# Expert weights streamed as slices of whole rows instead of 512-column blocks

### Which function is being tuned?

```python
for e in range(N_EXPERTS):                     # 32 experts
    gu = t @ w_gate_up[e] + b_gate_up[e]       # [256,1024] @ [1024,2048]
    gate = jnp.minimum(gu[:, ::2], SWIGLU_LIMIT)
    up = jnp.clip(gu[:, 1::2], -SWIGLU_LIMIT, SWIGLU_LIMIT)
    act = (up + 1.0) * gate * jax.nn.sigmoid(gate * SWIGLU_ALPHA)
    y = act @ w_down[e] + b_down[e]            # [256,1024] @ [1024,1024]
    out = out + combine[:, e:e + 1] * y.astype(jnp.float32)
```

### Which lines change?

A chunk is now a slice of the contraction in whole rows. A gate/up chunk is 2 blocks of 128 rows by all 2048 columns, so each partition gets 2 runs of 8 KB; a down chunk is 4 blocks by all 1024 columns, 4 runs of 4 KB. Bytes, chunk size, ring depth and the number of matmuls per job stay. Each slice adds to all four banks of gate and up (two of down), so that all four are complete only in the last slice; within it the banks are finished one after the other, 8 matmuls each. Two of the four banks are those that the gather writes. The scatters of the previous job's down product come after the first and the second slice of the next job, so that after the last job four scatter products and four additions follow, instead of two and two.

```diff
+GU_BANKS = 2 * D // CH
+DN_BANKS = D // CH
+ROWS_GU, ROWS_DN = 2, 4
+GU_SLICES, DN_SLICES = KB // ROWS_GU, KB // ROWS_DN
+JOB_CHUNKS = 2 * (GU_SLICES + DN_SLICES)
...
-        GU = bank[0:2]
+        GU = bank[6:8] + bank[0:2]
         Y = bank[2:4]
         Z = bank[4:6]
         XG = bank[6:8]
...
-        def chunk_rows(m, kk, first):
-
+        def chunk_row(m, r, c0, first):
+
+            cols = slice(c0, c0 + CH)
             if first and RING <= m < RING + EXTRA:
-                return extra[m - RING][kk // 4][:, kk % 4, :]
-            return ring[:, (m if first and m < RING else m - EXTRA) % RING, kk, :]
+                return extra[m - RING][r][:, cols]
+            chunk = ring[:, (m if first and m < RING else m - EXTRA) % RING, :, :].rearrange("p k n -> p (k n)")
+            width = 2 * D if m < 2 * GU_SLICES else D
+            return chunk[:, r * width:(r + 1) * width][:, cols]
...
             def load(n, src):
-                sp.dma_start(ring[:, n % RING, :, :], src).then_inc(chunk_in[n % RING], 16)
+                dst = ring[:, n % RING, :, :].rearrange("p k n -> p (k n)").rearrange("p (r n) -> p r n", r=src.shape[1])
+                sp.dma_start(dst, src).then_inc(chunk_in[n % RING], 16)
...
-                if m < 2 * GU_CHUNKS:
-                    w, c0 = w_gu, (m // 2) * CH
-                    cols = 2 * D
+                if m < 2 * GU_SLICES:
+                    w, k0, rows = w_gu, (m // 2) * ROWS_GU, ROWS_GU
                 else:
-                    w, c0 = w_dn, (m // 2 - GU_CHUNKS) * CH
-                    cols = D
-                return w[0, bass.ds(ex, 1), :, c0:c0 + CH].rearrange("a (k p) n -> p (a k) n", p=P)
+                    w, k0, rows = w_dn, (m // 2 - GU_SLICES) * ROWS_DN, ROWS_DN
+                return w[0, bass.ds(ex, 1), k0 * P:(k0 + rows) * P, :].rearrange("a (k p) n -> p (a k) n", p=P)
...
+            def scatter_back(job, d):
+
+                pe.wait_ge(y_ready[d], job)
+                if d == 0:
+                    pe.wait_ge(onewT_ready, job)
+                else:
+                    pe.wait_ge(scat_read, 4 * job + TT)
+                for t in range(TT):
+                    mm(Z[t][:, :], onewT[:, t * P:(t + 1) * P], y_sb[:, d * CH:(d + 1) * CH]).then_inc(scat_mm, 1)
+
+            def slice_products(ps, lhsT, k0, rows, m, c0, first, opens, closes):
+
+                for r in range(rows):
                     for a in range(2):
                         half = slice(SLOTS * a, SLOTS * (a + 1))
-                        last = nc.tensor.matmul(ps[half, :], lhsT[:, kk, half], chunk_rows(m + a, kk, first),
-                                                start=kk == 0 and not bias_is_in, stop=kk == KB - 1)
-                last.then_inc(chunks_used, 2)
+                        last = nc.tensor.matmul(ps[half, :], lhsT[:, k0 + r, half], chunk_row(m + a, r, c0, first),
+                                                start=opens and r == 0, stop=closes and r == rows - 1)
+                return last
...
+                for n in range(GU_BANKS):
+                    nc.tensor.matmul(GU[n][:, :], sel[:, :], b3[:, n * CH:(n + 1) * CH], start=True, stop=False)
+                for s in range(GU_SLICES - 1):
+                    chunks(2 * s)
+                    for n in range(GU_BANKS):
+                        last = gate_up(s, n)
+                    last.then_inc(slice_done, 1)
+                    if s < N_OUT:
+                        if first:
+                            down_bias(s)
+                        else:
+                            scatter_back(job, s)
+                chunks(2 * (GU_SLICES - 1))
+                for n in range(GU_BANKS):
+                    gate_up(GU_SLICES - 1, n).then_inc(slice_done, 1)
+                    if n >= 2:
+                        act_transpose(n - 2)
+
+                pe.wait_ge(oneh_ready, job + 2)
+                pe.wait_ge(gu_read, 4 * job + 2)
+                gather_half(0)
+                gather_half(1)
                 act_transpose(2)
...
+                for s in range(DN_SLICES):
+                    chunks(2 * (GU_SLICES + s))
+                    pe.wait_ge(actT_ready, 4 * job + 2 * s + 2)
+                    for d in range(DN_BANKS):
+                        last = down(s, d)
+                        if s == DN_SLICES - 1:
+                            last.then_inc(slice_done, 1)
+                    if s < DN_SLICES - 1:
+                        last.then_inc(slice_done, 1)
```

More of the change, by code:

```diff
@@ L46 @@
 N_DENSE = N_IN + N_OUT
-GU_CHUNKS = 2 * D // CH
-DN_CHUNKS = D // CH
-JOB_CHUNKS = 2 * (GU_CHUNKS + DN_CHUNKS)
+GU_BANKS = 2 * D // CH
[3 more added lines that the diff above has]
+JOB_CHUNKS = 2 * (GU_SLICES + DN_SLICES)
+GU_DONE = [s + 1 for s in range(GU_SLICES - 1)] + [GU_SLICES - 1 + GU_BANKS]
+DN_DONE = [GU_DONE[-1] + 1, GU_DONE[-1] + 1 + DN_BANKS]
+SLICE_DONE = GU_DONE + DN_DONE
+JOB_DONE = SLICE_DONE[-1]
 LINE = 384
@@ L170, in build @@
         extra = [[va[:, :, :].rearrange("p t n -> p (t n)"), gates[:, 0, :]], [r_hq[:, :], tT[:, :, :].rearrange("p k s -> p (k s)")]]
-        extra = [[h.rearrange("p (k n) -> p k n", k=KB // 2) for h in halves] for halves in extra]
         spl = gates[:, :, :].rearrange("p t n -> p (t n)")
@@ L296, in build @@
                              "onewT_mm", "onewT_ready", "sel_ready"))
-        chunks_used, gate_ready, gu_read, prod_ready, sigm_ready, act_ready, actT_mm, actT_ready = (
-            sem(n) for n in ("chunks_used", "gate_ready", "gu_read", "prod_ready", "sigm_ready",
+        slice_done, gate_ready, gu_read, prod_ready, sigm_ready, act_ready, actT_mm, actT_ready = (
+            sem(n) for n in ("slice_done", "gate_ready", "gu_read", "prod_ready", "sigm_ready",
                              "act_ready", "actT_mm", "actT_ready"))
-        y_ready, scat_mm, scat_read, stored = (sem(n) for n in ("y_ready", "scat_mm", "scat_read", "stored"))
+        y_ready = [sem(f"y_ready{d}") for d in range(DN_BANKS)]
+        scat_mm, scat_read, stored = (sem(n) for n in ("scat_mm", "scat_read", "stored"))
         def chunk_wait(eng, m, job, first):
@@ L372, in load_extra @@
                 for b in range(2):
-                    sp.dma_start(extra[n][b], src[:, 4 * b:4 * b + 4, :]).then_inc(extra_in[n], 16)
+                    sp.dma_start(extra[n][b], src[:, b, :]).then_inc(extra_in[n], 16)
             for m in sorted(range(RING), key=last_dense_use):
@@ L392, in _ @@
             for m in range(RING + EXTRA, JOB_CHUNKS):
-                sp.wait_ge(chunks_used, m - EXTRA - RING + 1)
+                sp.wait_ge(slice_done, SLICE_DONE[(m - EXTRA - RING) // 2])
                 load(m - EXTRA, job_chunk(0, m))
@@ L397, in job_loads @@
                 for m in range(JOB_CHUNKS):
-                    sp.wait_ge(chunks_used, JOB_CHUNKS * job + (m - RING + 1))
+                    done = SLICE_DONE[(m - RING) // 2] if m >= RING else SLICE_DONE[(m - RING) // 2] - JOB_DONE
+                    sp.wait_ge(slice_done, JOB_DONE * job + done)
                     load(m - EXTRA, job_chunk(pair, m))
@@ L408, in _ @@
                         job_loads(turn * PAIRS + i, i)
[L410 to L415, removed]
+            for d in range(N_OUT):
+                for t in range(TT):
+                    sp.wait_ge(scat_read, 4 * n_jobs + 2 * d + t + 1)
+                    sp.dma_start(out[0, t * P:(t + 1) * P, d * CH:(d + 1) * CH],
+                                 xres[:, t, d * CH:(d + 1) * CH]).then_inc(stored, 16)
             sp.wait_ge(stored, 16 * 2 * TT)
@@ L710, in act_out @@
                     act.wait_ge(actT_mm, 4 * job + n + 1)
-                    if n == GU_CHUNKS - 1:
+                    if n == GU_BANKS - 1:
+                        act.wait_ge(onewT_mm, job + 1)
                         nc.scalar.activation(onewT[:, :], Z[1][:, 2 * P:4 * P], ACT.Copy).then_inc(onewT_ready, 1)
@@ L724, in job_act @@
                 act_out(3)
-                for d in range(DN_CHUNKS):
-                    act.wait_ge(chunks_used, JOB_CHUNKS * job + 2 * (GU_CHUNKS + d + 1))
-                    nc.scalar.activation(y_sb[:, d * CH:(d + 1) * CH], Y[d][:, :], ACT.Copy).then_inc(y_ready, 1)
+                for d in range(DN_BANKS):
+                    act.wait_ge(slice_done, JOB_DONE * job + JOB_DONE - DN_BANKS + d + 1)
+                    nc.scalar.activation(y_sb[:, d * CH:(d + 1) * CH], Y[d][:, :], ACT.Copy).then_inc(y_ready[d], 1)
             with act.Fori(0, PAIRS) as i:
@@ L1019, in _, with scatter_out @@
                                         ALU.mult).then_inc(xgT_ready, 1)
[L1021 to L1026, removed]
+            def scatter_out(job):
+                for d in range(N_OUT):
+                    for t in range(TT):
+                        dve.wait_ge(scat_mm, 4 * job + 2 * d + t + 1)
+                        xs = xres[:, t, d * CH:(d + 1) * CH]
+                        nc.vector.tensor_tensor(xs, xs, Z[t][:, :], ALU.add).then_inc(scat_read, 1)
```

(66 more changed lines are left out.)

### What did one profiled run look like?

The page is one execution under the profiler, slowest core; times in us unless marked ns, Lnnn a source line. Parts: engine busy times, 40 slices in busy tenths (PEclk is TensorE's granted clock), DMA queues, the critical chain, the costliest instruction groups (busy, mean ns, idle before and its releaser), DMA issues.

```text
span 1321.8 us, 13839 instructions
## 1 busy us (share of the span) xinstructions
PE 1119.8 (85%) x5183; PEld 546.7 (41%) x5183; DVE 346.6 (26%) x783; ACT 239.6 (18%) x501; POOL 73.3 (6%) x129
## 2 busy tenths in 40 slices
PE   5889499789998988888889897979787888888888
PEld 4667388673342423232324242423232323232323
DVE  3587354632111111111111111111111111212121
ACT  4467366510110000000000000000000101010100
POOL 3323230000000000000000000000000000000000
PEclk8999799789999999999999899999999989898999
DMA  9956734487999999999999999999999999999996
GB/s 267 268 185 184 198 106 160 169 317 269 373 387 387 387 387 387 387 387 387 387 387 387 387 387 387 387 387 387 387 387 387 387 387 387 387 387 387 387 387 240
DMA packets 222921, 448.38 MB, mean 339 GB/s; under 512 B 4544, under 2 KB 9712, under 8 KB 222800
## 3 DMA queue, kind: packets, MB, share of 16 engines
q1 hardware_dynamic: 216480, 436.23, 90.1%
q10 hardware_dynamic: 4736, 6.43, 3.1%
q0 software_dynamic: 1680, 5.39, 1.4%
HBM read 440.69 MB, written 7.34 MB: 339 GB/s over the span
## 4 chain that ended last, share of the span: by engine, by line
DMA 40%; PE 40%; SPq 12%; ACT 2%; DVE 2%; issue 2%; POOL 0%; DVEq 0%; POOLq 0%; ACTq 0%
DMA ring<-in_expert_w_gate_up 34%; PE bank L1277 25%; PE bank L1083 13%; SPq L357 12%; DMA ring<-in_w_in 3%; DMA bias_line<-pT 3%; PE bank L1088 1%; ACT e L625 1%; DMA bt<-bias_line 0%; PE bank L1296 0%; ACT r_qb L727 0%; DVE gates L903 0%; ACT ring_r L558 0%; DVE e L841 0%; ACT r_k L713 0%
## 5 line engine op out<-in xcount | busy, mean ns | idle before, releaser
L1277 PE MATMUL bank<-ring,r_k 128*64 128x512 f32 x3040 | 710.4, 621 | 132.9 <-DMA ring<-in_expert_w_gate_up 118.1
L1277 PEld LDWEIGHTS bank<-ring,r_k 128*64 128x64 f32 x3040 | 248.1, 142 | 554.5 <-issue 553.5
L1032 DVE TENSOR_SCALAR gates<-bank 128x256 f32<-128x256 f32 x64 | 27.2, 425 | 642.8 <-PE bank L1277 642.8
L706 ACT ACTIVATE gates<-gates 128x256 f32<-128x256 f32 x64 | 26.7, 416 | 615.4 <-DVE gates L1032 615.4
L1083 PE MATMUL bank<-ring_r,xres_r 128*128 128x512 f32 (+1 forms) x416 | 107.4, 402 | 4.2 <-ACT ring_r L558 3.9
L1026 DVE TENSOR_TENSOR xres<-xres,bank 128x512 f32<-128x512 f32 x66 | 43.8, 684 | 165.3 <-PE bank L1083 165.3
L1083 PEld LDWEIGHTS bank<-ring_r,xres_r 128*128 128x128 f32 x416 | 77.5, 196 | 20.1 <-issue 4.1
L1083 PE MATMUL bank<-r_qb,pT 128*128 128x512 f32 x128 | 63.5, 618 | 11.1 <-ACT r_qb L727 11.1
L774 DVE TENSOR_TENSOR ring_r<-ring,ring_r 128x2048 fp32r<-128x2048 f32 (+1 forms) x30 | 66.2, 2214 | 16.1 <-ACT ring_r L558 16.1
L727 ACT ACTIVATE r_qb<-bank 128x512 f32<-128x512 f32 x32 | 19.1, 597 | 264.4 <-PE bank L1277 264.4
L1083 PE MATMUL bank<-pT,yb 128*128 128x128 f32 x544 | 65.3, 280 | 1.0 <-DVE pT L986 1.0
(11 more groups left out here) (178 smaller groups left out, 589.8 us busy)
## 6 DMA issues: line engine op xcount, KB each, us to landing
ring<-in_expert_w_gate_up SPq DMA_DIRECT2D x126, 2048.0 KB, 19.5
ring<-in_expert_w_down SPq DMA_DIRECT2D x64, 2048.0 KB, 19.5
ring<-in_w_in SPq DMA_DIRECT2D x12, 2048.0 KB, 14.1
bias_line<-pT ACTq DMA_DIRECT2D x2, 3072.0 KB, 38.0
bt<-bias_line POOLq DMA_DIRECT2D x16, 256.0 KB, 3.6
ring<-in_w_out SPq DMA_DIRECT2D x2, 2048.0 KB, 9.5
xres<-in_x SPq DMA_DIRECT2D x4, 512.0 KB, 3.9
ring<-in_w_in SPq DMA_DIRECT2D x1, 1024.0 KB, 5.1
```

The source lines that it names most:

```text
L706: nc.scalar.activation(sigm[:, n % 2, :], gate_c[:, n % 2, :], ACT.Sigmoid, scale=ALPHA).then_inc(sigm_ready, 1)
L1032: nc.vector.tensor_scalar(gate_c[:, n % 2, :], src[:, 0], LIMIT, None, ALU.min).then_inc(gate_ready, 1)
L1277: last = nc.tensor.matmul(ps[half, :], lhsT[:, kk, half], chunk_rows(m + a, kk, first), start=kk == 0 and not bias_is_in, stop=kk == KB - 1)
```

### How long did it take before?

| what | value |
|---|---|
| time, median of 3 | 1326.03 us |
| span of the profiled execution | 1321.8 us |
| TensorE matmuls busy | 1119.8 us (85%) |
| VectorE busy | 346.6 us (26%) |
| ScalarE busy | 239.6 us (18%) |
| the chain that ended last, by engine | DMA 40%, PE 40%, SyncE's queue 12% |
| moved by DMA | 448.38 MB, mean 339 GB/s |
| weight products of the experts | x3040 in the records, mean 621 ns |
| a 2 MB gate/up load, from issue to landing | 19.5 us |

### Did it help?

Change in run time: -5.2%.

The changed kernel takes 1254.68 us (median of 4 runs, 1253.62 to 1258.29) against 1324.86 us for the kernel before, run beside it (1322.38 to 1326.69): a ratio of 0.9476, 95% interval 0.9458 to 0.9494. It is 70.2 us faster. The profile is that of its slowest run, with a span of 1256.5 us.

What follows compares the result with a forecast made beforehand. The prediction took the weight transfer to bound the kernel from about 400 to 1300 us. From 1326 us, 65 less for longer packets and 2.5 more for the end gave 1264 us, with a range of 1238 to 1322 us.

Steps and rivals of the forecast that it cites:

- What bounds the jobs: From about 400 to 1300 us the weight transfer binds: 65.0 us a job at 387 GB/s, TensorE 56 with waits.
- The main cause: In the weight loads, part of a cost per packet goes with 8 and 4 KB packets instead of 2 KB.
- half of the way: Per job, half the gain between 65 us and TensorE's 56: 4.5 us over 14.5 jobs, 65 us less.
- the longer end: At the kernel's end, two more scatter products of a pair and two more additions are exposed: about 2.5 us more.
- The SwiGLU behind one slice: In each job, the SwiGLU of four banks follows one slice, but the gather of 3.74 us still covers most.
- the pause in the releases: Between buffer releases in a job, a pause of some 14 us is shorter than the 20 us of loads in flight.
- The strongest other side: In the weight transfer, 387 GB/s is the memory's rate, nothing gained: 1330 us; slower by over 0.2% had chance 0.10.

Runs made afterwards that it cites:

- its control: The changed kernel with every 2 MB chunk loaded by two transfers of 1 MB instead of one, runs of 8 and 4 KB kept; 1256.1 us.

### Why was the prediction right, and the size it got short?

**What bounds the jobs: right.** The prediction said that the weights' DMA sets the pace of the 16 expert jobs, at 387 GB/s with its engines full, and that TensorE needs less than the 65.0 us a job takes. After the change DMA still sets it, at 418 GB/s and 60.2 us a job, with TensorE busy 714 of 800 us. That is 53.7 us of TensorE's work in a job, where the prediction added up 54.

**The main cause: right.** The prediction put the gain down to a cost per packet, which packets of 8 and 4 KB pay less often. The change raised the weights' rate from 387 to 418 GB/s because each transfer is cut into fewer and longer pieces, runs that are contiguous in memory and in SBUF. Shown by taking that one thing back: with the same slices, the same order of work and gate and up still read in whole rows, but packets of 2 KB, the kernel took 1328.24 us and moved 387 GB/s; its control with 8 and 4 KB took 1256.1 us at 418 GB/s. The packets are 72 us, all of the gain and a little more. In the kernel before, the 2 KB pieces lay apart in memory and side by side in SBUF, and in this one those of gate and up the other way round; both gave 387 GB/s, so it takes both sides. Everything else in the change costs 2.8 us (1328.24 against 1325.21 us for the kernel before: the medians differ by 3.0, the ratio of 1.0021 gives 2.8, and its interval 0.7 to 4.8).

**Runs, more exactly than packets.** On SyncE's queue a packet is a run, and the two cannot be told apart. With half of the 2 KB transfers issued by GpSimd they can: its 180 transfers hold 92160 runs and left 46080 packets of weights in the trace, two runs in each (50640 packets, less 1680 of other work and 16 small ones per transfer). As an estimate from the fitted line, at the 159.8 ns of a 4 KB packet that half would have raised the rate to 398 GB/s and saved some 27 us. The rate stayed at 387 GB/s and the time at 1327.65 us, so the cost goes with the run. This is one run of one kernel.

**Nothing for the other readings.** If whole rows in order had suited the memory better, the kernel with 2 KB packets would have kept two thirds of the gain; it kept none. With 16 KB runs, taken from places 32 or 64 KB apart, it was fastest: 1235.62 us, 429 GB/s. If the issuer had been the limit, giving half of the transfers to GpSimd would have raised the rate at 2 KB; it stayed at 387 GB/s, 1327.65 us. Twice as many transfers of half the size changed nothing, 1256.1 us.

**The term that was mis-sized.** The step was "half of the way" between no gain and TensorE's 56 us: 4.5 us a job over 14.5 jobs, 65 us. The profiles show 65.0 - 60.2, 4.8 us a job, and the 72.1 us between 2 KB packets and their control are 15 jobs of it. With the longer end the prediction forecast 62 us less and 70.2 were measured. That 1264 comes within 10 us of 1254.68 is in part luck: half was a guess, since no row of the kernel before had weights in longer packets. One line now gives the size: 9.4 ns per packet and 37.6 ns per KB on each engine, fitted to 387 and 418 GB/s, foretold 410 GB/s for 4 KB and 429 for 16 KB, and both were measured. At 2 KB the 9.4 ns are 11% of a packet's 84.6.

The Trainium skill, page "HBM Reference", section "Specifications (TRN2)", has about 425 GB/s for a core streaming alone; the 418 and 429 GB/s here lie on either side of it. The Trainium skill, page "DMA: Bandwidth & Descriptors", section "Why small descriptors are slow (HBM only)", names two costs: a fixed overhead of some 3 cycles per packet, and 32 bytes of descriptor for each DMA operation. The cost measured here, 9.4 ns, is larger than the first: as an estimate, it is 8 cycles of the 850 MHz that the Trainium skill states on the same page, section "Where 436 GB/s comes from". It also did not fall where two runs shared a packet, so it is not that overhead per packet alone. The measurement decides. The 37.6 ns per KB are 436 GB/s over 16 engines, which agrees with the ceiling of 435 GB/s that the Trainium skill states in this last section.

**The longer end: right.** The prediction charged about 2.5 us for the four scatter products and four additions that follow the last weights. From the last weight product to the end it was 5.9 us before and is 8.3 us now, 2.4 more. (Its two terms, 1.98 and 0.69, add up to 2.67.)

**The SwiGLU behind one slice and the pause in the releases: right, no cost shows.** The prediction said that the gather still covers most of the SwiGLU, and that some 14 us between two releases of buffers are less than the loads in flight last. The fourth bank's result is ready at 749.63 us, while the gather keeps TensorE busy until 751.79 us. The pause is 11.5 us, shorter than was said, against 17.5 us from the issue of a load to its landing, and the rate holds at 418 GB/s. The kernel with packets of 2 KB bounds what the new order costs in all at 2.8 us, of which the end is 2.4.

**The strongest other side did not come.** It was that 387 GB/s is the memory's own rate, for a kernel of 1330 us. Memory gave 429 GB/s with longer runs.

### What carries over to other kernels?

A rate that stands still with the DMA engines full need not be the rate of the memory: divide the engines' time by the packets, and ask what the same bytes cost in longer runs, contiguous on both sides. Going from 2 KB runs to 8 and 4 KB was worth 5.2% of the whole kernel here, and the size of a transfer (1 or 2 MB) made no difference. The layout that gives long runs may cost a new order of accumulation; it was free here because the banks fit and the gather covered the SwiGLU behind the last slice.

### What was unexpected of the hardware?

SyncE's DMA instructions can look like the bottleneck without being it: 2.67 us for each transfer of 1 MB, back to back (42.76 us for 16), yet half of them moved to another queue left the rate at 387 GB/s. With the queue empty a transfer of 2 MB took it 0.37 us, and beside GpSimd's queue one of 1 MB took 4.37 us, so the instruction's length is mostly a wait for the transfers ahead.

With runs of 2 KB, GpSimd's queue put two runs into a packet: 194.14 MB in 50640 packets, 3.8 KB each, against 2.0 KB on SyncE's. The rate did not rise from 387 GB/s. So the count of recorded packets can mislead, and the cost goes with the contiguous runs; that was seen in one run and not tried further.

The cost per run goes on beyond 8 KB: from runs of 8 and 4 KB to 16 KB the rate rose from 418 to 429 GB/s, and the time fell by another 19.1 us.
